# Both directions of the triangular joins in turn on four PSUM banks, and the last projections on two banks of their own

## The edit

The products of both directions are issued in turn in one loop, all on banks 2 to 5. The projections that stood between the directions move in between the products. Groups 14 to 17 of the projections alternate on banks 6 and 7 (before: bank 0 alone), and the gate products alternate on banks 0 and 1 up to the ninth. Waits and the order of the copies follow. The diff, cut to its core:

```diff
         def proj_bank(n):
-            return banks[0 if n >= 14 else n % 2]
+            return banks[6 + n % 2 if n >= 14 else n % 2]
         def gate_bank(i):
-            return banks[i % 2 if i < 3 else 1]
+            return banks[i % 2 if i < 9 else 1]
...
-        Q32_BANKS = ((2, 4), (3, 5))
-        JOIN32_BANKS = ((6, 7), (2, 4))
-        Q64_BANKS = ((3, 5), (6, 7))
-        JOIN64_BANKS = ((2, 4), (3, 5))
+        JOIN_BANKS = ((2, 4), (3, 5))
...
                         if n == 0:
-                            pe.wait_ge(proj_taken.sem, proj_taken.prev(b, 18))
+                            pe.wait_ge(gate_tanh.sem, gate_tanh.at(b, 9))
...
-                        elif n == 14:
-                            pe.wait_ge(gate_tanh.sem, gate_tanh.next(b, 3))
-                        elif n >= 15:
-                            pe.wait_ge(proj_taken.sem, proj_taken.at(b, n))
+                        elif n in (14, 15):
+                            pe.wait_ge(oz_made.sem, oz_made.at(b, 4))
...
+            def q32(b):
+
+                pe.wait_ge(unblocked.sem, unblocked.at(b, 2))
                 for c in range(NCH):
+                    for d in range(DIRS):
+                        for n in range(2):
+                            k, r = 2 * n + d, 2 * n + 1 - d
+                            mm = pe.matmul(banks[JOIN_BANKS[d][n]][blk(r), BLK * c:BLK * c + BLK], nmat[blk(k), NCH * d + c, blk(r)],
+                                           diagonals(d)[1][blk(k), NCH * d + c, :], start=True, stop=True)
+                            if c == NCH - 1:
+                                mm.then_inc(Q_done.sem, 1)
...
+            def q64(b):
+
+                pe.wait_ge(dZ_taken.sem, dZ_taken.at(b, 6))
+                pe.wait_ge(Zt_placed.sem, Zt_placed.at(b, 4))
+                for p, (first, n) in enumerate(PARTS):
                     for i in range(n):
+                        for d in range(DIRS):
+                            own, other, m = HALVES[d], HALVES[1 - d], NCH * d + first + i
+                            mm = pe.matmul(banks[JOIN_BANKS[d][p]][other, 64 * i:64 * i + 64], nmat[own, m, other], Zt[own, m, own],
+                                           start=True, stop=True)
+                            if i == n - 1:
+                                mm.then_inc(Q_done.sem, 1)
...
             def later_gate(i, b):
-                pe.wait_ge(gate_tanh.sem, gate_tanh.at(b, i - 1 if i == 3 else i))
+                pe.wait_ge(gate_tanh.sem, gate_tanh.at(b, i if i >= 10 else i - 1))
...
-                q32(0, b, 124, 0 if last else 1)
-                q32(1, b, 125, 0 if last else 1)
+                if not last:
+                    project(124, 2, b - 1)
+                q32(b)
                 later_gate(3, b)
-                join32(0, b, 126, 0 if last else 2)
-                join32(1, b, 128, 1)
+                if not last:
+                    project(126, 2, b - 1)
+                project(128, 2, b - 1)
+                join32(b)
                 later_gate(4, b)
-                project(129, 2, b - 1)
+                project(130, 2, b - 1)
                 later_gate(5, b)
-                q64(0, b, 131, 2)
+                q64(b)
                 later_gate(6, b)
-                q64(1, b, 133, 1)
-                join64(0, b, 134, 2)
+                project(132, 3, b - 1)
+                join64(b)
                 later_gate(7, b)
-                join64(1, b, 136, 1)
+                project(135, 4, b - 1)
                 later_gate(8, b)
-                project(137, 7, b - 1)
+                project(139, 5, b - 1)
                 later_gate(9, b)
...
                     if step == 0:
                         later_gate(10, b)
+                        pe.wait_ge(proj_taken.sem, proj_taken.prev(b, 18))
...
+                take_join64(0)
+                take_join64(1)
+                take_gate(7, b)
                 take_projection(16, b - 1)
-                take_gate(7, b)
-                take_join64(0)
                 take_gate(8, b)
-                take_join64(1)
...
+                take_q64(0)
+                take_q64(1)
                 if not last:
                     low_w(0, w_lo_made.at(b, 1))
-                take_q64(0)
                 rg_piece("ix", 0, b)
-                take_q64(1)
```

More of the change, by code:

```diff
@@ L914, in phase_a @@
                 project(112, 16 if b == HEADS - 2 else 8, b)
-            def q32(d, b, first_unit, units):
-                pe.wait_ge(unblocked.sem, unblocked.at(b, d + 1))
-                project(first_unit, units, b - 1)
+            def q32(b):
+                pe.wait_ge(unblocked.sem, unblocked.at(b, 2))
                 for c in range(NCH):
[L921 to L926, removed]
@@ L928, in join32 @@
-            def join32(d, b, first_unit, units):
-                pe.wait_ge(Q_taken.sem, Q_taken.at(b, 2 * d + 2))
-                project(first_unit, units, b - 1)
-                for c in range(NCH):
[L933 to L948, removed]
-                    for i in range(n):
[L950 to L961, removed]
-                    for i in range(n):
-                        mm = pe.matmul(banks[bank][own, 64 * i:64 * i + 64], Q64[other, first + i, :],
-                                       Z[other, NCH * d + first + i, other], start=True, stop=True)
-                    mm.then_inc(dZ_done.sem, 1)
+                    for d in range(DIRS):
[5 more added lines that the diff above has]
+                                mm.then_inc(Q_done.sem, 1)
@@ new lines, in join32 @@
+            def join32(b):
+                pe.wait_ge(Q_taken.sem, Q_taken.at(b, 4))
+                for c in range(NCH):
+                    for d in range(DIRS):
+                        for n in range(2):
+                            k, r = 2 * n + d, 2 * n + 1 - d
+                            bank, diagonal = banks[JOIN_BANKS[d][n]], diagonals(d)[0][blk(r), NCH * d + c, :]
+                            mm = pe.matmul(bank[blk(k), BLK * c:BLK * c + BLK], Q32[blk(r), c, :], diagonal, start=True, stop=True)
+                            if n == d:
+                                mm = pe.matmul(bank[blk(r), BLK * c:BLK * c + BLK], diagonal, Q32[blk(r), c, :], start=True, stop=True)
+                            if c == NCH - 1:
+                                mm.then_inc(dZ_done.sem, 1)
@@ new lines, in q64 @@
+            def q64(b):
+                pe.wait_ge(dZ_taken.sem, dZ_taken.at(b, 6))
+                pe.wait_ge(Zt_placed.sem, Zt_placed.at(b, 4))
+                for p, (first, n) in enumerate(PARTS):
+                    for i in range(n):
+                        for d in range(DIRS):
+                            own, other, m = HALVES[d], HALVES[1 - d], NCH * d + first + i
[3 more added lines that the diff above has]
+                                mm.then_inc(Q_done.sem, 1)
@@ new lines, in join64 @@
+            def join64(b):
+                pe.wait_ge(Z_placed.sem, Z_placed.at(b, 8))
+                pe.wait_ge(Q_taken.sem, Q_taken.at(b, 8))
+                for p, (first, n) in enumerate(PARTS):
+                    for i in range(n):
+                        for d in range(DIRS):
+                            own, other, m = HALVES[d], HALVES[1 - d], NCH * d + first + i
+                            mm = pe.matmul(banks[JOIN_BANKS[d][p]][own, 64 * i:64 * i + 64], Q64[other, first + i, :],
+                                           Z[other, m, other], start=True, stop=True)
+                            if i == n - 1:
+                                mm.then_inc(dZ_done.sem, 1)
@@ L1343, in take_join32 @@
                     for n in range(2):
-                        k, r, bank = 2 * n + d, 2 * n + 1 - d, banks[JOIN32_BANKS[d][n]]
+                        k, r, bank = 2 * n + d, 2 * n + 1 - d, banks[JOIN_BANKS[d][n]]
                         act.wait_ge(dZ_done.sem, dZ_done.at(b, 2 * d + n + 1))
@@ L1350, in take_join32, with take_join64 @@
                                            ACT.Copy).then_inc(dZ_taken.sem, 1)
[L1352 to L1355, removed]
+                def take_join64(p):
+                    first, n = PARTS[p]
+                    for d in range(DIRS):
+                        own, other = HALVES[d], HALVES[1 - d]
+                        act.wait_ge(dZ_done.sem, dZ_done.at(b, 5 + 2 * p + d))
                         act.activation(Z[own, head_part(d, first, n), other],
-                                       banks[bank][own, 0:64 * n].rearrange("p (c i) -> p c i", i=64), ACT.Copy).then_inc(dZ_taken.sem, 1)
+                                       banks[JOIN_BANKS[d][p]][own, 0:64 * n].rearrange("p (c i) -> p c i", i=64), ACT.Copy).then_inc(dZ_taken.sem, 1)
                 act.wait_ge(Zt_cleared.sem, Zt_cleared.at(b, 1))
@@ L1813, in take_q32, with take_q64 @@
                         dve.wait_ge(Q_done.sem, Q_done.at(b, 2 * d + n + 1))
```

(9 more changed lines are left out.)

## The computation

```python
    kk = jnp.einsum('bhncd,bhnsd->bhncs', k * beta[..., None], k) * decay
    tmat = jnp.where(strict, kk, 0.0) + jnp.eye(CHUNK, dtype=jnp.float32)
    rhs = jnp.concatenate([v * beta[..., None], k * (beta * jnp.exp(g))[..., None]], axis=-1)
    sol = lax.linalg.triangular_solve(tmat, rhs, left_side=True, lower=True, unit_diagonal=True)
...
    proj = h @ w_in
...
    o_f, s_f = gated_delta_chunked(q, k, v, g[:, :, 0], beta[:, :, 0], s0[:, 0])
    o_b, s_b = gated_delta_chunked(flip(q), flip(k), flip(v), flip(g[:, :, 1]), flip(beta[:, :, 1]), s0[:, 1])
```

## Where the time went without the edit

| | |
|---|---|
| time, median of 3 runs | 1337.68 us (1336.01 to 1340.44) |
| span of the profiled execution | 1339.0 us |
| TensorE busy | 1268.8 us, 95% of the span |
| VectorE busy | 977.1 us, 73% |
| ScalarE busy | 734.0 us, 55% |
| TensorE's share of the chain that ended last | 76% |
| VectorE's, ScalarE's share of it | 10%, 6% |

### One profiled run, no edit

The page is one execution under the profiler, slowest core; times in us unless marked ns, Lnnn a source line. Parts: engine busy times, 40 slices in busy tenths (PEclk is TensorE's granted clock), DMA queues, the critical chain, the costliest instruction groups (busy, mean ns, idle before and its releaser), DMA issues.

```text
span 1339.0 us, 24181 instructions
## 1 busy us (share of the span) xinstructions
PE 1268.8 (95%) x8648; PEld 1118.5 (84%) x8648; DVE 977.1 (73%) x2030; ACT 734.0 (55%) x1728; POOL 128.8 (10%) x137
## 2 busy tenths in 40 slices
PE   6899899999999999999999999999996997999997
PEld 2499888998999899889979997998896755788886
DVE  4674887997898789879987997898789838532221
ACT  4443666647764766567477647665765647221110
POOL 3000001100010101010001100010100000321220
PEclk9899999999999999999999999999997898999999
DMA  8313012111111201111211112111211065434240
GB/s 314 124 32 89 21 37 64 50 50 57 44 35 53 72 25 50 55 63 35 66 57 35 43 50 72 29 50 54 64 35 53 17 260 195 158 104 141 73 138 32
DMA packets 95288, 100.31 MB, mean 75 GB/s; under 512 B 4389, under 2 KB 81446, under 8 KB 94154
## 3 DMA queue, kind: packets, MB, share of 16 engines
q1 hardware_dynamic: 92234, 88.38, 21.4%
q0 software_dynamic: 2944, 10.49, 2.0%
HBM read 83.55 MB, written 15.30 MB: 74 GB/s over the span
## 4 chain that ended last, share of the span: by engine, by line
PE 76%; DVE 10%; ACT 6%; issue 6%; SPq 0%; DVEq 0%; DMA 0%; ACTq 0%
PE bank L1081 14%; PE bank L758 13%; PE bank L760 12%; PE bank L759 12%; PE bank L971 3%; PE bank L892 2%; PE bank L1027 2%; PE bank L854 2%; PE bank L1022 2%; PE bank L1042 2%; PE bank L1057 1%; PE bank L963 1%; PE bank L951 1%; PE bank L1067 1%; DVE arena L1642 1%
## 5 line engine op out<-in xcount | busy, mean ns | idle before, releaser
L758 PE MATMUL bank<-hT_hi,w_hi 128*128 128x384 f32 (+1 forms) x1182 | 439.2, 372 | 24.0 <-DVE w_lo L1558 11.9
L760 PE MATMUL bank<-hT_hi,w_lo 128*128 128x384 f32 (+1 forms) x1182 | 402.0, 340 | 0.0
L759 PE MATMUL bank<-hT_lo,w_hi 128*128 128x384 f32 (+1 forms) x1182 | 401.5, 340 | 0.0
L758 PEld LDWEIGHTS bank<-hT_hi,w_hi 128*128 128x128 f32 x1182 | 224.6, 190 | 42.8 <-DVE w_lo L1558 13.3
L759 PEld LDWEIGHTS bank<-hT_lo,w_hi 128*128 128x128 f32 x1182 | 225.1, 190 | 6.0 <-issue 0.3
L760 PEld LDWEIGHTS bank<-hT_hi,w_lo 128*128 128x128 f32 x1182 | 223.9, 189 | 0.0
L1400 ACT ACTIVATE arena<-bank,arena 128x128 f32<-128x128 f32 x272 | 78.1, 369 | 113.6 <-PE bank L1042 113.5
L1642 DVE SCALAR_TENSOR_TENSOR arena<-arena 128x1154 f32<-128x1154 f32 x96 | 136.1, 1418 | 5.8 <-DVE arena L1642 3.2
L1081 PE MATMUL bank<-wo_hi,ot_hi 128*128 128x512 f32 x288 | 113.3, 393 | 7.0 <-DVE wo_lo L1943 5.3
L1081 PE MATMUL bank<-wo_lo,ot_hi 128*128 128x512 f32 x288 | 112.7, 391 | 0.0
L1081 PE MATMUL bank<-wo_hi,ot_lo 128*128 128x512 f32 x288 | 112.7, 391 | 0.0
(11 more groups left out here) (236 smaller groups left out, 2229.5 us busy)
## 6 DMA issues: line engine op xcount, KB each, us to landing
w_raw<-w_in SPq DMA_DIRECT2D x51, 512.0 KB, 4.0
arena<-scr_G SPq DMA_DIRECT2D x16, 576.0 KB, 4.6
arena<-x_sample SPq DMA_DIRECT2D x16, 512.0 KB, 7.6
arena<-ada_w SPq DMA_DIRECT2D x8, 1024.0 KB, 17.0
wo<-w_out SPq DMA_DIRECT2D x4, 2048.0 KB, 16.2
ot<-scr_o SPq DMA_DIRECT2D x7, 1024.0 KB, 6.6
scr_o<-arena POOLq DMA_DIRECT2D x8, 576.0 KB, 5.4
scr_o<-arena POOLq DMA_DIRECT2D x8, 512.0 KB, 2.9
```

The costliest lines, as they stand in the source:

```text
L758: pe.matmul(out, w_hi[:, slot, k], hT_hi[:, k, cols], start=first, stop=False)
L759: pe.matmul(out, w_hi[:, slot, k], hT_lo[:, k, cols], start=False, stop=False)
L760: return pe.matmul(out, w_lo[:, slot, k], hT_hi[:, k, cols], start=False, stop=last)
```

## Expected

TensorE was taken to set the pace in the joins. Savings of 29 us (products and the bank 0 wait) less 5 us of new waits for copies gave 24 us gained, 1314 us, range 1302 to 1326.

## On the chip

The kernel now needs 2.4% less time.

The kernel after takes 1304.78 us in the median (1303.83 to 1306.59), the kernel before 1336.85 us. The ratio is 0.9756, with a 95% interval from 0.974 to 0.9772: 32.1 us faster. The profiled execution has a span of 1303.0 us, against 1339.0 us. Of these 36 us, 4.9 lie ahead of the first join product (at 186.3 us before, 181.4 after), in start-up work that the change leaves alone; from there to the end the span fell from 1152.7 to 1121.6 us, by 31.1 us.

A forecast was written before the change was run, and what follows sets the result against it.

The forecast's parts named there:

- TensorE sets the pace in the joins, so its time counts.: Triangular joins: TensorE runs without a gap apart from 0.67 us, so its saved time counts until a VectorE or ScalarE copy binds.
- Quarters of the array work at once, so the 64 by 64 products take half: 20 us.: Two 64 by 64 join products: alternating directions uses two array quarters, saving half of 20.1 us and 20.1 us, 20 us.
- The first 32 by 32 product brings 4 us, its partner nothing, as issue may bind.: 32 by 32 join products: 4 us saved of the first one's 12.1 us, since issue may bind; nothing for its partner.
- The wait of 0.67 us for bank 0 goes, 5 us.: Joins: a projection's wait for ScalarE to empty bank 0 goes with two banks, 5 us in eight heads.
- Waiting for copies of both directions takes back 0.6 us a head, 5 us.: Joins: TensorE waits about 0.3 us for VectorE's four copies and as much for ScalarE's six, losing 5 us in all.
- The rival that the forecast named: Join products: quarters do not overlap, three stages each wait 0.5 us for copies, 12 less 5 us: 1344 us; slower 0.05.
- Its other doubt: Joins: VectorE's own work is the bound behind TensorE, so part of the gain is lost; the range's upper end allows this.

## Afterwards

### Why the prediction was right in its sum and wrong in several steps

The main cause: the four products of the joins take less of TensorE's time, 62.9 us before and 35.3 us after in all eight heads, and TensorE sets the pace there. With both directions' products in one block but one direction wholly ahead of the other the kernel took 1323.9 us; in turn it takes 1304.8 us. So 19 of the 32 us come from issuing the directions in turn. The other 13 us come with four blocks in place of eight, the moved waits and the new banks; 9 of them are product time too (62.9 to 53.6 us). No run parts blocks from waits. But at its products the kernel before waited for 2.6 us in all, so moving those waits can't have brought much, and the new banks with their waits, put alone into the kernel before, brought 3 us at the median: 1334.9 us against 1337.9 beside it (ratio 0.9966 to 1.0, so 0 to 4.5 us). Yet the four blocks in turn need the new banks: on the old ones that order took 1334.9 us, as ScalarE's emptying of banks 0 and 1 then held TensorE for 32.5 us, where it had held it for 6.4 us before.

The forecast was 1314 us with 1302 to 1326; the time is 1304.8 us, 32 us gained against 24. That the sum came so near is in part luck: 5 us were counted for a wait that did not go, and some 9 us beside the products were left out. Step by step:

- *TensorE sets the pace in the joins, so its time counts.* Right in the main. From the first head's first product to the end the profiled execution fell from 1152.7 to 1121.6 us, by 31.1 us, while the products fell by 27.6 us. From one head's first product to the next head's, the time fell from 124.1 us (310.38 to 434.51) to 120.2 us (422.53 to 542.76), or to 121 us in the two heads with a late record (below). Where TensorE got ahead of ScalarE, in the first step of the scan, part of it came back.
- *Quarters of the array work at once, so the 64 by 64 products take half: 20 us.* Right: 38.0 to 19.1 us, 18.9 us gained. Where one direction's matmuls came wholly ahead of the other's, a product took 2.06 us for both; in runs of five and four, 1.70 us; in turn, 1.19 us, which is what one direction alone took before. The Trainium skill says, in TensorEngine Tiling (Array Packing), section Key Properties, that different tiles can run weight loads and matmuls in parallel; the trace agrees, 36 records in 1.19 us in turn against 2.06 us apart.
- *The first 32 by 32 product brings 4 us, its partner nothing, as issue may bind.* Too little: 6.0 us and 2.6 us. The partner's 108 records take 1.05 us in a head; before, two blocks of 54 took 0.83 and 0.69 us. In two of the eight heads one record came late, by some 0.8 us; without that the partner's gain would be 4.3 us. The fear itself was not empty: records start 16 ns apart in two tiles, 11 ns in three, 8.9 ns in four (the first product now) and 8.7 ns in six (the partner now). Two tiles more than four brought next to nothing; whether issue or something else holds the step near 9 ns, no run shows.
- *The wait of 0.67 us for bank 0 goes, 5 us.* Wrong. It was not the last thing that TensorE had to wait for: right behind it in the order stood the wait for ScalarE's squares of q, which come from the same stretch of ScalarE's work. The 5.4 us in eight waits became 5.4 us in seven waits for the squares, also where the banks alone were changed. With the wait for the squares put behind two units of projection the kernel took 1301.1 us, 3.6 us less, and a head 119.6 us in place of 120.2: this wait was on the path, and a reordering, not a bank, was what shortened it. 2.3 of the 5.4 us came back as waits for VectorE's copies at the second small product.
- *Waiting for copies of both directions takes back 0.6 us a head, 5 us.* Wrong, and that a loss of this size came elsewhere is luck. Next to none of it came up at the products (under 0.3 us in all): VectorE's four copies ended at 304.7 us, the next product began at 305.3 us, as TensorE itself had been held at the head of the joins. (The VectorE pass ahead of the copies, which the forecast called a square pass, is a multiplication of the RG-LRU branch, held by ScalarE's square.) What came was in the first step of the scan, where TensorE's wait for ScalarE to scale the first solved chunk (L1401) grew from 4.6 to 10.1 us in all. There ScalarE's own work was the limit. In the kernel after it reaches that scaling without a pause, while TensorE waits for it from 442.67 to 443.89 us:

```profile
438.74 0.58 ACT L1246 ACTIVATE arena<-bank,arena 128x384 f32<-128x384 f32 x1
439.41 1.36 ACT L1382 ACTIVATE arena<-arena 128x1154 f32<-128x1154 f32 x1
440.80 1.35 ACT L1384 ACTIVATE arena<-arena 128x1154 f32<-128x1154 f32 x1
442.06 0.47 ACT L1203 ACTIVATE arena<-bank 128x384 f32<-128x384 f32 x1
442.43 1.16 ACT L1387 ACTIVATE arena<-arena 128x1154 f32<-128x1154 f32 x1
443.48 1.13 ACT L1401 ACTIVATE arena<-bank,arena 128x128 f32<-128x128 f32 x4
```

  The wait grows as TensorE gets there sooner, also where no products were merged: 4.6 us before, 6.2 with the banks alone and the eight blocks kept, 8.2 with four blocks and one direction ahead of the other, 10.1 in turn. The Trainium skill says, in TensorEngine Tiling (Array Packing), section PSUM Bottleneck, that tiling speeds TensorE up but not the emptying of PSUM; the trace agrees, with VectorE's four copies at 1.91 us before and after.
- *Nothing was counted for fewer blocks.* This is the largest term left out. A head is shorter by 3.9 us; its products are shorter by 3.46 us (7.66 to 4.20 us in a head without a late record), and two waits take 0.87 us back (0.45 to 1.22 us in the scan, 0.67 to 0.78 us at the head of the joins), so 1.3 us a head are found elsewhere, 9 us over the whole run. The edges of a block are the place that the timeline of before shows:

```profile
310.11 0.34 PE L760 MATMUL bank<-hT_hi,w_lo 128*128 128x386 f32 x1
310.38 0.76 PE L923 MATMUL bank<-arena 32*32 32x32 f32 x36
311.06 0.44 PE L758 MATMUL bank<-hT_hi,w_hi 128*128 128x386 f32 x1
311.34 0.34 PE L759 MATMUL bank<-hT_lo,w_hi 128*128 128x386 f32 x1
```

  Projection matmuls start 0.175 us apart (their usual step); here 0.27 us pass into the block and 0.28 us out of it. That is 0.2 us a block, 0.8 us for four blocks fewer. Another 0.25 us a head is the banks': in the first step of the scan the projection behind the first product with the inverses started 0.62 us after it (334.94 us), just after ScalarE had emptied the last projection group (334.79 us). The change moves that wait behind the projection, and the step is 0.36 us; with the banks alone it was 0.36 us too. The rest, some 0.25 us, is not placed. The Trainium skill says, in TensorEngine Tiling (Array Packing), section Key Properties, that a change of the tiling mode drains TensorE; the edges fit that, but no run here parts a drain from other costs of the edge.

The sum by what was measured: the products gained 27.6 us and the new waits in the scan took 5.5 us. Of the 31.1 us gained from the first product on, 9 us are then left for what lies beside the products; they are a remainder, not a measurement. The forecast had 24 for the products, 5 for the bank, less 5, and nothing beside them.

The rival that the forecast named, quarters that do not overlap and 12 us of new waits for the copies of both directions, did not come true in either part. Its other doubt, that VectorE's work is the next bound behind TensorE, held for ScalarE instead: the wait in the scan is ScalarE's. The loss that the change was close to was not named: with the old banks the four blocks in turn wait 32.5 us for ScalarE to empty banks 0 and 1. What keeps it off is the second bank of each kind.

### What to carry to other kernels

Small matmuls that sit in different tiles of the array should be issued in turn, not one tile's run behind another's; in the profile the sign is the step from one record's start to the next, which was 61 ns in one quarter of the array and 30 ns in two in turn. Merging blocks, with the waits and banks it needs, was worth 13 us here even without the turns. But it takes away the filler between the blocks: see first which buffers the filler will now use back to back, since a second bank that brings 3 us before may carry the whole gain after. Before a wait is counted as saved, look for the next wait in program order with the same engine behind it, and before a loss is counted, ask which engine's work TensorE will then run ahead of.

### What was not expected of the hardware

- Matmuls of different quarters overlap also when they come in runs of five and four: 36 records in 1.70 us, between 1.19 us in turn and 2.06 us as two whole runs.
- Records of six 32 by 32 tiles in turn started 8.7 ns apart, of four tiles 8.9 ns; in two tiles they had started 16 ns apart, in three 11 ns. In these products the gain from more tiles ended at four.
- A wait on TensorE cost more than its idle time: 0.94 us of the stream for 0.66 us of idle, as the records around it no longer overlap.
- In two heads of the profiled execution of the kernel after, the last record of the second small product came 0.84 us after the one before it, with 0.64 us of idle time and no releaser named ("issue"). The profiled execution with the wait moved later had none, others had smaller ones. The cause stays open.
